# x laid out a second time with features in the rows, x by tokens behind later weight pieces, and parameters as columns

## The edit

`x` comes to the core twice: by tokens as before, and as `x_turned`, the same values with features in the rows, prepared ahead of the launch. A pair of turned tiles (256 KB) lands in `xt`, which lies in the upper half of `y`. SyncE issues pair 0 first and pair p+1 behind piece p. The chunks of `x` by tokens move behind pieces 3 to 6, each ahead of the next piece (pieces 4 to 7). ScalarE and VectorE read the pairs from `xt`, and TensorE's transposes of `x` go. Pair n+1 is scaled behind piece n, pair 0 ahead of the unit. The squares move from behind pieces 4 and 5 to behind pieces 5 and 6, the square root and `block_root` from behind piece 6 to behind piece 7; `root_rows` stays behind piece 6 of TensorE. The parameters are laid out as columns ahead of the launch and loaded to `pc` by three transfers of ScalarE's queue: the gains first, the other two behind piece 2. Their transposes and copies go, and so does GpSimd's clearing of `prow`. `lam_rows` moves to make room. `NORM_TURNED` only renumbers a semaphore.

```diff
-        lam_rows = y[:, 24 * T:25 * T].rearrange("p (v n) -> p v n", v=4)
+        lam_rows = y[:, 8 * T:9 * T].rearrange("p (v n) -> p v n", v=4)
-        prow = y[:, 0:3 * P].rearrange("p (t n) -> p t n", t=3)
+        xt = yt[:, 16:32, :]
...
-                sp.dma_start(x[:, :, part], d["x"][0].rearrange("(t p) n -> p t n", p=P)[:, :, part]).then_inc(s_x[c], 16)
-
-            def row_load(ap, tile, first, n):
-                sp.dma_start(prow[first:first + n, tile, :], ap).then_inc(s_par[1 + min(tile, 1)], 16)
-
-            def parameter_rows(part):
-
-                if part == 0:
...
-            x_chunk(0)
+                sp.dma_start(x[:, :, part], d["x"][0].rearrange("(t p) n -> p t n", p=P)[:, :, part]).then_inc(s_x, 16)
+
+            def x_turned(n):
+
+                rows = d["x_turned"].rearrange("(f p) n -> p f n", p=P)
+                sp.dma_start(xt[:, 2 * n:2 * n + 2, :], rows[:, 2 * n:2 * n + 2, :]).then_inc(s_xt[n], 16)
+
+            x_turned(0)
...
                             sp.dma_start(dst(w_raw[p % RING][:, :]), src).then_inc(s_w[p % RING], 16)
-                        if stage == "lru" and first == 0 and p < 3:
-                            x_chunk(p + 1)
-                        if stage == "lru" and first == 0 and 3 <= p < 6:
-                            parameter_rows(p - 3)
+                        if stage == "lru" and first == 0:
+                            if p < 7:
+                                x_turned(p + 1)
+                            if 3 <= p < 7:
+                                x_chunk(p - 3)
...
         @block.gpsimd
         def _(pool):
-            nc.gpsimd.memset(y[:, 0:3 * P], 0.0)
             nc.gpsimd.memset(ones[:, :], 1.0).then_inc(s_set, 1)
             pool.wait_ge(s_used, 2)
             pool.dma_start(sinks[:, :], d["l0_sinks"].partition_broadcast(P)).then_inc(s_misc, 16)
...
                 if t == 0:
-                    for c in range(4):
-                        sc.wait_ge(s_x[c], 16)
+                    sc.wait_ge(s_x, 4 * 16)
                 nc.scalar.drain()
                 return nc.scalar.activation(scr_a[:, 0:D], x[:, t, :], ACT.Square, accum_out=stat[:, 0, t:t + 1])
...
-                pair, b = TURN_ORDER[k][n], turned_bank(k, n)
-                gains = G_L0 if k == 0 else G_L1
-                sc.wait_ge(s_n["psum"], NORM_BANKS[k] + n + 1)
-                if k == 0 and n == 0:
-                    sc.wait_ge(s_pc, 1)
-                if k == 1:
+                pair, gains = TURN_ORDER[k][n], G_L0 if k == 0 else G_L1
+                if k == 0:
+                    sc.wait_ge(s_xt[pair], 16)
+                    if n == 0:
+                        sc.wait_ge(s_gains, 16)
+                else:
+                    sc.wait_ge(s_n["psum"], NORM_TURNED[k] + n + 1)
 
                     sc.wait_ge(s_used, pieces_before("out0", 3) + pair + 1 if pair >= 4 else pieces_before("out0", 0))
                 for h in range(2):
-                    last = copy(act[:, 2 * pair + h, 0:T], half_of(b, h), scale=pcol(gains, 2 * pair + h))
+                    src = xt[:, 2 * pair + h, :] if k == 0 else half_of(turned_bank(k, n), h)
+                    last = copy(act[:, 2 * pair + h, 0:T], src, scale=pcol(gains, 2 * pair + h))
                 last.then_inc(s_n["hi"], 1)
...
+            sc.dma_start(pc[:, 0, 0:32], d["param_cols"][:, 0, 0:32]).then_inc(s_gains, 16)
             sc.dma_start(ident[:, :], d["const_a"][:, 0:P]).then_inc(s_ident, 16)
-            sc.wait_ge(s_set, 1)
-            sc.dma_start(prow[0:32, 0, :], d["norm_gains"].rearrange("l (a b) -> (l a) b", b=P)).then_inc(s_par[0], 16)
 
             def parameters():
 
                 sc.wait_ge(s_misc, 16 * N_MISC)
-                sc.wait_ge(s_pc, 3)
+                sc.wait_ge(s_par, 32)
+                sc.wait_ge(s_pc, 1)
...
+            def other_parameters():
+                sc.dma_start(pc[:, 0, 32:P], d["param_cols"][:, 0, 32:P]).then_inc(s_par, 16)
+                sc.dma_start(pc[:, 1:3, :], d["param_cols"][:, 1:3, :]).then_inc(s_par, 16)
+
+            sc.wait_ge(s_set, 1)
             nc.scalar.activation(parts[:, 0, 0:1], ones[:, 0:1], ACT.Sqrt)
             def highs(k, *tiles):
                 return [lambda n=n: turned_high(k, n) for n in tiles]
 
+            turned_high(0, 0)
             split("lru")(0, placed({
-                0: highs(0, 0, 1), 1: highs(0, 2), 2: highs(0, 3), 3: highs(0, 4),
-                4: [*highs(0, 5), lambda: input_square(0)],
-                5: [*highs(0, 6), lambda: input_square(1).then_inc(s_n["sum"], 1)],
-                6: [*highs(0, 7), lambda: norm_root(0)]}))
+                0: highs(0, 1), 1: highs(0, 2), 2: [*highs(0, 3), other_parameters], 3: highs(0, 4), 4: highs(0, 5),
+                5: [*highs(0, 6), lambda: input_square(0)],
+                6: [*highs(0, 7), lambda: input_square(1).then_inc(s_n["sum"], 1)],
+                7: [lambda: norm_root(0)]}))
...
+                pair, gains = TURN_ORDER[k][n], G_L0 if k == 0 else G_L1
                 ve.wait_ge(s_n["hi"], NORM_BANKS[k] + n + 1)
                 for h in range(2):
                     f = 2 * pair + h
-                    last = stt(act[:, f, T:2 * T], half_of(b, h), pcol(gains, f), act[:, f, 0:T].bitcast(F32),
+                    src = xt[:, f, :] if k == 0 else half_of(turned_bank(k, n), h)
+                    last = stt(act[:, f, T:2 * T], src, pcol(gains, f), act[:, f, 0:T].bitcast(F32),
                                ALU.mult, ALU.subtract)
                 last.then_inc(s_n["lo"], 1)
...
             def other_columns():
-                ve.wait_ge(s_pps, 3)
-                nc.vector.tensor_copy(pc[:, 1:3, :], PS[:, 6, 0:2 * P].rearrange("p (t n) -> p t n", t=2))\
-                    .then_inc(s_pc, 1)
-                drain()
                 ts(sub_g[:, :], pcol(G_SUB, 0), 1.0 - LAMBDA_INIT, None, ALU.mult)
...
             def first_parameters():
-                ve.wait_ge(s_pps, 2)
-                nc.vector.tensor_copy(pc[:, 0, 32:P], PS[:, 6, 32:P]).then_inc(s_pc, 1)
+                ve.wait_ge(s_par, 32)
...
             def lows_of(k, *tiles):
                 return [lambda n=n: turned_low(k, n) for n in tiles]
 
-            ve.wait_ge(s_pps, 1)
-            nc.vector.tensor_copy(pc[:, 0, 0:32], PS[:, 6, 0:32]).then_inc(s_pc, 1)
             ve.wait_ge(s_ident, 16)
-            drain()
+            turned_low(0, 0)
             split("lru")(0, placed({
-                0: lows_of(0, 0, 1), 1: lows_of(0, 2), 2: lows_of(0, 3), 3: lows_of(0, 4), 4: lows_of(0, 5),
-                5: lows_of(0, 6), 6: [*lows_of(0, 7), lambda: block_root(0)],
-                7: [first_parameters, lambda_sums, clear_history]}))
+                0: lows_of(0, 1), 1: lows_of(0, 2), 2: lows_of(0, 3), 3: lows_of(0, 4), 4: lows_of(0, 5),
+                5: lows_of(0, 6), 6: lows_of(0, 7),
+                7: [lambda: block_root(0), first_parameters, lambda_sums, clear_history]}))
...
                 pair, b = TURN_ORDER[k][n], turned_bank(k, n)
-                if k == 0:
-                    te.wait_ge(s_x[n // 2], 16)
-                else:
-                    te.wait_ge(s_free, bank_count("out0", 3 - pair // 2, 2))
-                buffers = 4 if k == 0 else 3
-                if n >= buffers:
-                    te.wait_ge(s_n["lo"], NORM_BANKS[k] + n - buffers + 1)
+                te.wait_ge(s_free, bank_count("out0", 3 - pair // 2, 2))
+                if n >= 3:
+                    te.wait_ge(s_n["lo"], NORM_BANKS[k] + n - 2)
...
-            def gain_columns():
-                te.wait_ge(s_par[0], 16 * N_PARAM[0])
-                nc.tensor.transpose(PS[:, 6, 0:32], prow[0:32, 0, :], ident[0:32, 0:32]).then_inc(s_pps, 1)
-
-            def first_columns():
-                te.wait_ge(s_par[1], 16 * N_PARAM[1])
-                te.wait_ge(s_pc, 1)
-                nc.tensor.transpose(PS[:, 6, 0:P], prow[:, 0, :], ident[:, :]).then_inc(s_pps, 1)
-
-            def other_columns():
-                te.wait_ge(s_par[2], 16 * N_PARAM[2])
-                te.wait_ge(s_pc, 2)
-                for t in range(2):
-                    r = nc.tensor.transpose(PS[:, 6, t * P:(t + 1) * P], prow[:, 1 + t, :], ident[:, :])
-                r.then_inc(s_pps, 1)
...
-            gain_columns()
-            turn(0, 0)
-            turn(0, 1)
-
-            def lru_and_columns(p, i):
-                lru(p, i)
-                if i == 0 and p == 1:
-                    other_columns()
-            stage_loop(te, "lru", run("lru"), lru_and_columns, placed({
-                **{p: turns(0, p + 2) for p in range(5)}, 5: [*turns(0, 7), first_columns], 6: [lambda: root_rows(0)]}))
+            stage_loop(te, "lru", run("lru"), lru, placed({6: [lambda: root_rows(0)]}))
...
+def parameter_columns(inputs):
+
+    cols = np.zeros((P, 3, P), np.float32)
+    for (tile, first), name in ((G_L0, "norm_gains"), (G_MOD, "norm_w_2"), (CONV_W, "l0_conv_w"), (CONV_B, "l0_conv_b"),
```

(41 more changed lines are left out.)

17 lines of the change are left out of this document (removed).

## What the kernel has to compute

```python
h = rmsnorm(x, norm_gains[0])            # x * rsqrt(mean(x*x) + eps) * gain
z = h @ w_in                             # l0_w_in, 2048 rows
lru_x, lru_gate, q, k, v, swa_gate = split_cols(z, EVEN_SPLITS)
lru_x = causal_depthwise_conv(lru_x, conv_w, conv_b)
y_a = rg_lru(lru_x, gx_w, gx_b, ga_w, ga_b, lru_lambda) * silu(lru_gate)
```

## Where the time went without the edit

| what | value |
|---|---|
| median of three runs | 2627.25 us |
| profiled execution: time, span | 2626.83 us, 2624.9 us |
| TensorE busy, share of the span | 2563.3 us, 98% |
| VectorE, ScalarE busy | 1711.5 us, 1273.6 us |
| granted TensorE clock, mean | 0.994 |
| DMA | 540.64 MB, mean 206 GB/s |

### Profiler output for the unedited kernel

How to read it: one execution, slowest core, us unless ns; L and a number is a source line. 1 busy time by engine, 2 the same in 40 slices (tenths; PEclk the granted TensorE clock), 3 DMA queues, 4 the chain that set the end, 5 groups by cost and what they waited for, 6 DMA issues and landing times.

```text
span 2624.9 us, 40140 instructions
## 1 busy us (share of the span) xinstructions
PE 2563.3 (98%) x14510; PEld 2244.2 (85%) x14510; DVE 1711.5 (65%) x2664; ACT 1273.6 (49%) x1798; POOL 30.2 (1%) x53
## 2 busy tenths in 40 slices
PE   8999999999998999999999999999999999999998
PEld 8999888888977888998999988878888888888886
DVE  5878888886886755555565665467775555555644
ACT  5656455556566434444444444454444444444444
POOL 1000000000000000000000000000000000000000
PEclk9999999999999999999999999999999999999999
DMA  7564878874675755656577766658876556666664
GB/s 242 173 205 152 283 222 250 246 228 147 214 235 168 221 187 163 190 172 189 156 253 245 251 221 190 190 178 282 288 232 192 184 188 189 190 189 188 204 191 150
DMA packets 444984, 540.64 MB, mean 206 GB/s; under 512 B 24667, under 2 KB 335478, under 8 KB 443830
## 3 DMA queue, kind: packets, MB, share of 16 engines
q1 hardware_dynamic: 440582, 520.89, 63.2%
q0 software_dynamic: 3792, 17.39, 2.1%
q10 hardware_dynamic: 480, 0.61, 0.1%
HBM read 536.69 MB, written 2.10 MB: 205 GB/s over the span
## 4 chain that ended last, share of the span: by engine, by line
PE 80%; DVE 8%; ACT 4%; DVEq 3%; DMA 2%; issue 2%; ACTq 1%; SPq 0%
PE banks L2193 19%; PE banks L2196 19%; PE banks L2194 19%; PE banks L2178 6%; PE banks L2181 6%; PE banks L2179 6%; DVE w_lo L1411 3%; DMA w_raw<-in_l_w_in 1%; DVEq L1392 1%; ACT w_hi L767 1%; PE banks L2647 1%; DVE ada_ring L1389 1%; PE banks L2689 1%; PE banks L2704 1%; PE banks L2628 1%
## 5 line engine op out<-in xcount | busy, mean ns | idle before, releaser
L1411 DVE TENSOR_TENSOR w_lo<-w_raw,w_hi 128x1024 fp32r<-128x1024 f32 (+2 forms) x840 | 972.9, 1166 | 627.5 <-ACT w_hi L767 593.7
L767 ACT ACTIVATE w_hi<-w_raw 128x1024 fp32r<-128x1024 f32 (+2 forms) x840 | 841.7, 1011 | 922.0 <-PE banks L2196 718.7
L2193 PE MATMUL banks<-w_hi,act_hl 128*128 128x512 f32 (+2 forms) x2464 | 956.9, 388 | 9.0 <-DVE act_hl L1476 2.2
L2194 PE MATMUL banks<-w_hi,act_hl 128*128 128x512 f32 (+2 forms) x2464 | 949.2, 385 | 0.0
L2196 PE MATMUL banks<-w_lo,act_hl 128*128 128x512 f32 (+2 forms) x2464 | 688.7, 385 | 1.7 <-DVE w_lo L1411 1.7
L2193 PEld LDWEIGHTS banks<-w_hi,act_hl 128*128 128x128 f32 x2464 | 464.3, 188 | 103.5 <-issue 3.9
L2194 PEld LDWEIGHTS banks<-w_hi,act_hl 128*128 128x128 f32 x2464 | 464.8, 189 | 85.4 <-issue 0.2
L2196 PEld LDWEIGHTS banks<-w_lo,act_hl 128*128 128x128 f32 x2464 | 451.3, 188 | 86.0 <-DVE w_lo L1411 2.1
L2178 PE MATMUL banks<-act_hl,w_hi 128*128 128x256 f32 x1696 | 444.7, 292 | 15.4 <-ACT w_hi L767 5.3
L2179 PE MATMUL banks<-act_hl,w_hi 128*128 128x256 f32 x1696 | 430.1, 284 | 0.0
L2178 PEld LDWEIGHTS banks<-act_hl,w_hi 128*128 128x128 f32 x1696 | 324.8, 192 | 30.2 <-issue 8.4
(11 more groups left out here) (329 smaller groups left out, 1577.6 us busy)
## 6 DMA issues: line engine op xcount, KB each, us to landing
w_raw<-in_od_w_in SPq DMA_DIRECT2D x256, 512.0 KB, 3.9
w_raw<-in_ev_w_in SPq DMA_DIRECT2D x256, 256.0 KB, 3.8
w_raw<-in_l_w_in SPq DMA_DIRECT2D x96, 512.0 KB, 4.4
w_raw<-in_l_w_in SPq DMA_DIRECT2D x136, 256.0 KB, 3.7
ada_ring<-in_ada_turned SPq DMA_DIRECT2D x128, 256.0 KB, 4.8
w_raw<-in_l_w_out SPq DMA_DIRECT2D x64, 512.0 KB, 4.8
y_mix<-in_ada_turned SPq DMA_DIRECT2D x128, 256.0 KB, 3.9
const_b<-in_ada_w SPq DMA_DIRECT2D x128, 256.0 KB, 4.6
```

The source lines that it names most:

```text
L767: last = nc.scalar.activation(dst(w_hi[p % RING][:, :]), src(w_raw[p % RING][:, :]), ACT.Copy)
L1411: last = tt(dst(w_lo[p % RING][:, :]), src(w_raw[p % RING][:, :]), dst(w_hi[p % RING][:, :]).bitcast(F32), ALU.subtract)
L2193: mm(out, ah, hi, start=start, stop=False, skip_group_check=True)
L2194: r = mm(out, al, hi, start=False, stop=False, skip_group_check=True)
```

## A guess before measuring

Up to 71.59 us alternating ScalarE and VectorE work, entered by the first square of x, was the bound. Terms gave S = 36.0; minus 26.43 and gains of 2.9, the end moves +6.7, to 2634.0 us (2631.5 to 2635; with rivals 2625.5 to 2636.5).

## On the chip

Change in run time: +0.26%.

The changed kernel takes **2632.96 us** (median of 20 runs, 2630.15 to 2637.47), the kernel before takes 2625.53 us beside it (20 runs, 2622.9 to 2628.64). The ratio is 1.0026, 95% interval 1.002 to 1.0032: slower by 7.4 us in the medians, 6.8 by the ratio. The forecast was 2634.0. The profiled execution took 2633.18 us for a span of 2631.1, at a mean clock of 0.991.

A forecast was written before the change was run, and what follows sets the result against it.

The forecast's parts named there:

- S: Start of ScalarE's first square of x, once its last chunk lands: 26.43 before, forecast 36.0.
- GpSimd's small transfers: GpSimd's small loads ahead of its large ones, said to hold up SyncE's queue by 2.0 us (bounds 0.2 and 2.2).
- rival 1: Queues meet only at the edge: small transfers cost 0.2, the rest passes beside the block; S = 32.9, end +3.6; chance 0.20.
- The large ones: GpSimd's large transfers, 3.07 MB, said to add 7.5 us before the last chunk of x lands.
- the last chunk comes behind the block: On SyncE's queue, x's last chunk lands only after GpSimd's large block from 24.8, with 1.26 MB then left.
- The landing: Time from the queue having moved the last chunk's bytes until it has landed: 0.9 us.
- Rival 2: Last chunk lands in time, SyncE's queue keeping its pace beside GpSimd's: S = 26.5, end -2.8, 2624.5 us; chance 0.10.
- a sharing by bytes: Alternative in which SyncE's and GpSimd's queues share by bytes, not packet for packet: S = 31.8, end +2.5.
- The waits for pieces 8 and 9: ScalarE's waits of 1.13 and 0.46 us behind the condition rows, said to go; gain 2.5 on the way to the first bank.
- G: End of TensorE's idle time ahead of piece 16, first of the third unit: 71.59 before, forecast near 78.5.
- Rival 4: More is late behind S, piece 6 or 8 held or packets slowed: 2 us on top, 2636.0; chance 0.07.
- rival 3: Piece 7 at half clock shortens TensorE's gap before piece 16, so the clock fall may stay out: +5.2, 2632.5; chance 0.10.

The follow-up runs named there:

- first experiment: Changed kernel with GpSimd's first transfers later, behind piece 3 of TensorE instead of piece 1: 2627.42 us, ratio 1.0007 to the kernel before.
- all three edits: Changed kernel with GpSimd's transfers behind piece 3, condition rows behind piece 8, squares, root and diagonals together behind piece 6: 2622.64 us, ratio 0.9988.
- both gates: Changed kernel with GpSimd's program behind piece 3 and its condition rows behind piece 8, order of squares unchanged: 2624.64 us, ratio 0.9994.
- the columns alone: Kernel before with only the parameters loaded as columns, x still loaded and transposed as before: 2626.52 us, ratio 0.9999.
- GpSimd's conditions later: Changed kernel with only GpSimd's two condition-row transfers moved behind piece 8: 2628.42 us, ratio 1.0006.
- short rows: Changed kernel with each condition-row load cut into four loads of 2 KB rows instead of 8 KB: 2632.84 us, ratio 1.0022.

## Review

### Why the prediction was right

**The entry, S = 36.0, came at 35.45, but by luck: three terms were off, and their errors nearly cancel.**
- The rate: where GpSimd sent nothing (first experiment, 5 to 24 us) SyncE's queue moved 6.62 MB, 0.348 MB/us; 7.14 MB take 20.5 us (forecast 20.1, and 0.5 for the parameter columns, which are in the 0.348).
- GpSimd's small transfers: up to 24 us the changed kernel moved 6.31 MB where that one moved 6.62; 0.31 MB are 0.9 us at the most, not 2.0. The row that I had chosen, 0.02 MB in 3 us, is of a queue that had little to send. By their own 0.14 MB they would cost 0.4, so rival 1 with its 0.2 was nearer.
- The large ones: the 7.14 MB are through at about 31.7, before the block of long rows is over. That leaves 31.7-5.0-20.5-0.9 = 5.3 for them, not 7.5. So the step "the last chunk comes behind the block" failed: it passed beside it. At 25 us 0.63 MB were left, rival 1's 0.62, and not 1.26.
- The landing: 35.45-31.7 = 3.7 us behind the volume, not 0.9. In the three kernels with GpSimd behind piece 3 the same volume is through at 25.5 to 25.7, before any long row, and the square starts 2.7 us (GpSimd later), 2.2 (all three edits) and 1.5 (both gates) behind it. This was not in the sum. A chunk has landed when the slowest of its parts has; which engine was last, and why, is not shown.

The volume with both gates (the queues from 5 to 26 us; 0.69 MB had been moved up to 5 us):

```profile
q1 hardware_dynamic: 6467, 7.27, 103.2%
```

Together 5.0+20.5+0.9+5.3+3.7 = 35.4. So the path was that of rival 1, whose volume is through at 24.8+7.2 = 32.0; it put S at 32.9, for want of the last term. The forecast's S was near for paying too much for GpSimd's transfers (7.5+2.0 for 5.3+0.9) and too little for the landing (0.9 for 3.7). Rival 2 fell: S is far beyond 29.3.

The trace after agrees here with the Trainium skill, "DMA: Bandwidth & Descriptors", section "Queues, rings and completion order", on turns between the queues: 249 to 253. How long a turn is, this doesn't decide: the profile's packets are single rows (253 carry 0.37 MB, 1.5 KB each), and turns of ten rows from either queue would give the same counts. So the prediction's reading that packets of many descriptors would mean a sharing by bytes does not follow, and the trace doesn't speak against the page's packet.

**From S on.** The way to the first bank took 51.44-35.45 = 15.99, forecast 15.4. The terms agree to 0.1 except for the last: between the low half of piece 10 and the bank lie 0.51 us of idle time, the same as with the columns alone. The waits for pieces 8 and 9 went as said, and this way got shorter by 1.90 instead of 2.5. But the waits were not the cause that I took them for: without them alone, in the kernel before, the way is 43.81-26.22 = 17.59, 0.3 shorter. VectorE's rows have the rest. The squares stand one piece further back, so there is one piece less between them and the bank. From the first low half behind the squares to the mean it was 35.12-33.19 = 1.93, with a pair's low half in it, and is 43.40-42.26 = 1.14; and the low half and copy between the diagonals and the lambda sums, 38.54-37.24 = 1.30, are gone. That is 2.09 less. The other steps are 0.19 longer: VectorE's wait for piece 10 went (0.3), and the 0.51 came. From the bank to G it was 27.27 before and is 26.75, 0.52 shorter (0.4): the copy of the columns, since the columns alone made it 26.76. So G moved by 9.02-1.90-0.52 = +6.60, forecast +6.7; it ended at 78.19 and not 78.5.

**TensorE's side.** It started at 7.53 (7.45). Pieces 0 and 1 ended at 16.13 and not 15.25: up to about 13.5 us products of 128x256 start 0.21 us apart and not 0.12, in both kernels, and the earlier start puts more of them there (the low half of piece 0 takes 1.91 us, that of piece 1 1.12); I had subtracted only the transposes. GpSimd therefore issued from 16.44, and not 15.5. The new gap was 10.89 (some 12). Piece 6 behind it ran at a granted clock of 0.50, piece 7 at 0.95, hidden as the rest of TensorE's work there; root product and piece 7 stayed hidden. Rival 4 fell too, no piece behind S was waited for. So did rival 3: the gap before piece 16 was 3.67 again, and the clock behind it fell again (0.56 from 80 to 82 us, the level of 1.2 GHz for most of that stretch).

**The size.** G by +6.60, the span by +6.2, the medians by +7.4. The 0.8 between the first and the last is within the scatter of executions (each kernel's range is over 5 us). The forecast of 2634.0 stood on 2627.25, from three runs; on the 2625.53 of the twenty its +6.7 gives 2632.2.

### What to carry to other kernels

Before a transfer is put further back in a queue, add up the bytes ahead of it until it lands, and look at what the other queues send in that time and in which row length: the queues here moved as many rows each, so 5.5 and 8 KB rows next to rows of 1 and 2 KB took 1.73 of 2.10 MB. An engine that starts earlier releases its gates earlier; move the gate of a transfer that is not urgent together with the work that it was set by. A change that loses by 0.3% may hold a gain that its side effects hide. Here two gates and the old order turned a ratio of 1.0026 into 0.9988. And compare a forecast with its trace term by term: a sum that comes out right can hold wrong terms.

### What the runs showed of the hardware

- Two queues on the same 16 engines move equally many packets, here single rows, at different row lengths too: 249 to 253 with up to 8 KB against 1 to 2 KB, 401 to 403 with the conditions in rows of 2 KB.
- A full queue was held up by another queue's small packets for 0.9 us at the most (0.14 MB of them, 0.4 us by volume).
- The last chunk, on a full queue, landed 1.5 to 2.7 us after the queue had moved its bytes where no long rows were beside it (three executions), and 3.7 us after it beside them (one).
- TensorE's first products start 0.21 us apart up to 13.4 us and 0.12 us apart from 13.6 us on, although the granted clock reads 1.00 from 7 us on. With the turned layout the change comes between about 11.2 and 13.9 us, from one execution to another; where it comes first (GpSimd's conditions later) GpSimd issues behind piece 1 at 15.56, where it comes late (short rows) at 16.64. The kernel before has 0.21 up to 13.5 us as well.
